# Hybrid encoder layer on eight cores: splitting of x interleaved pair by pair, fill work dealt out anew at the first softmax and the last heads, first transfers halved

## The diff under test

- The first two key chunks and the first tile of `xt` are loaded, split and waited for in halves of 512 columns. Ahead of the first product TensorE runs 18 matmuls of 512 columns over a tile of zeros.
- In the split of `x`, the steps of the squares, `comb` and the position factors come in another order, and one of the two squares on VectorE goes to ScalarE. The turn of 1/rms comes one position sum earlier. The splits of the first keys into hi and lo wait until the first query steps, and the copies of the position sums go ahead of them.
- The order of the steps from Q to the end of the first pair of heads, and in the last pair of heads, is another one: U, Q, G, F, A and G units lie in other places between scores, turns and weights times values.
- From the first turn of the heads' output to the second turn of x1, at most 3 chunks past the first of the next step with weights are made ahead. One more hi buffer is there until the first turn of the queries. The bias of the gates is laid out in two contiguous pieces, and the first is loaded later.

```diff
+NEAR = 3
+IDLE_TURNS = 18
-SQUARES_DVE = (HALVES - 2, HALVES - 1)
+SQUARES_DVE = (HALVES - 2,)
 ...
-    out = FIRST_KEYS + [("V", 0, 0), ("V", 0, 1), ("PS", 0), ("PS", 1), ("PS", 2), ("RT", 0), ("PS", 3), ("RT", 1), ("PS", 4)]
-    out += [("Q", 0, 0), ("AT", 0), ("Q", 0, 1), ("AT", 1)] + unit("U", 0) + unit("Q", 1) + [("QT", 0)]
-    out += unit("U", 1) + [("QT", 1), ("UT", 0)] + unit("G", 0) + [("UT", 1), ("V", 0, 2)] + unit("G", 1)
-    out += [("CH", 0), ("V", 0, 3), ("S", 0)] + unit("F", 0) + unit("F", 1)
+    out = FIRST_KEYS + [("V", 0, 0), ("V", 0, 1), ("PS", 0), ("PS", 1), ("RT", 0), ("PS", 2), ("RT", 1), ("PS", 3), ("PS", 4)]
+    out += [("Q", 0, 0), ("AT", 0), ("Q", 0, 1), ("AT", 1)] + unit("Q", 1) + [("QT", 0)]
+    out += [("U", 0, 0), ("QT", 1), ("U", 0, 1), ("U", 1, 0), ("U", 1, 1), ("G", 0, 0), ("UT", 0), ("G", 0, 1), ("UT", 1)] + unit("G", 1)
+    out += [("CH", 0), ("V", 0, 2)] + unit("F", 0) + [("S", 0), ("V", 0, 3)] + unit("F", 1)
     for p in range(PAIRS):
         a, b = 2 * p, 2 * p + 1
         if p == 0:
-            out += [("T", a, 0), ("S", b), ("T", a, 1)] + unit("G", 2)
+            out += [("T", a, 0), ("S", b), ("G", 2, 0), ("T", a, 1), ("G", 2, 1)]
         else:
-            out += [("V", p, 0), ("T", a, 0), ("S", b), ("T", a, 1), ("V", p, 1), ("V", p, 2)]
+            out += [("V", p, 0), ("T", a, 0), ("S", b), ("V", p, 1), ("T", a, 1), ("V", p, 2)]
 ...
-            out += [("oT", 0), ("V", p, 3), ("A", 0, 0), ("PV", a), ("T", b, 0), ("OS", a), ("A", 0, 1), ("ON", a),
-                    ("T", b, 1), ("A", 1, 0), ("PV", b), ("OS", b), ("G", 3, 0), ("ON", b)]
-    out += [("oT", 1), ("A", 1, 1), ("A", 0, 2), ("A", 0, 3), ("G", 3, 1), ("mT", 0), ("A", 1, 2), ("A", 1, 3)]
+            out += [("oT", 0), ("V", p, 3), ("A", 0, 0), ("A", 0, 1), ("PV", a), ("T", b, 0), ("OS", a), ("G", 3, 0),
+                    ("ON", a), ("T", b, 1), ("A", 1, 0), ("PV", b), ("OS", b), ("G", 3, 1), ("ON", b)]
+    out += [("oT", 1), ("A", 1, 1), ("A", 0, 2), ("A", 0, 3), ("A", 1, 2), ("mT", 0), ("A", 1, 3)]
 ...
-MAKES_CHUNKS = {_s: _after[0][-1] != "T" and _after[0] not in ("CH", "OS", "ON")
+MAKES_CHUNKS = {_s: (_after[0][-1] != "T" or _after[0] == "RT") and _after[0] not in ("CH", "OS", "ON")
 ...
-GATES = {("G", 1, 0): 0, ("V", 0, 3): 1, ("A", 1, 1): 2, ("G", 3, 1): 3}
+GATES = {("G", 1, 0): 0, ("V", 0, 2): 1, ("V", PAIRS - 1, 3): 2, ("A", 0, 2): 3}
 ...
-HI_POOL = [(64 + 4 * r, None, None) for r in range(HI_SLOTS)]
+HI_POOL = [(64 + 4 * r, None, None, None) for r in range(HI_SLOTS)] + [(184, None, None, ("QT", 0))]
 ...
 def makes_until(s):
 ...
+    if STEP["oT", 0] <= here < STEP["x1T", 1]:
+        after = next(FIRST[a] for a in SCHEDULE[here + 1:] if COUNT[a])
+        n = min(n, after + NEAR)
     return n
 ...
-            load_chunk(keys0)
-            for k in range(KT):
+            load_keys(0, 0)
+            for n in range(2):
+                sp.dma_start(xt_tiles[0][:, half(n)], xt[0][:, half(n)]).then_inc(x0_in[n], 16)
+            load_keys(1, 0)
+            for k in range(1, KT):
                 sp.dma_start(xt_tiles[k][:], xt[k]).then_inc(xt_in[k], 16)
-                if k == 0:
-                    load_chunk(keys1)
+                if k == 1:
+                    load_keys(0, 1)
+                    load_keys(1, 1)
 ...
                 load_chunk(j)
-                if n == 5:
+                if n == 9:
+                    sp.wait_ge(k_done, 4)
                     load_bias(0, gate_f)
 ...
                 # ScalarE
                 elif kind == "RT":
                     act.wait_ge(rstd_turned, c + 1)
                     nc.scalar.copy(rstd_row[:, half(c)], bank(c)).then_inc(rstd_ready, 1)
-                    for keys in KEYS_OF_HALF[c]:
+                elif s == ("Q", 0, 1):
+                    for keys in KEYS_OF_HALF[0] + KEYS_OF_HALF[1]:
                         keys_hi(keys)
 ...
             # VectorE, ahead of the schedule
             los_until(5)
             position_lo(0)
+            comb(1)
             los_until(6)
-            comb(1)
             position_lo(1)
             square_x(2)
             los_until(7)
+            position_lo(2)
             comb(2)
-            position_lo(2)
-            square_x(3)
             values_lo(("V", 0, 0))
             los_until(8)
+            position_lo(3)
             comb(3)
-            position_lo(3)
             los_until(9)
             position_lo(4)
 ...
                 # VectorE
-                elif s == ("PS", SUMS - 1):
-                    for keys in KEYS_OF_HALF[0] + KEYS_OF_HALF[1]:
-                        keys_lo(keys)
+                elif s == ("Q", 0, 0):
                     dve.wait_ge(gain_in, 16)
                     dve.wait_ge(a_done, SUMS + 1)
                     for n in range(2):
                         nc.vector.tensor_tensor(a_nat[:, half(n)], bank(4 + n), gain_mix[:, half(n)], ALU.mult)\
                             .then_inc(a_copied, 1)
+                elif s == ("U", 0, 0):
+                    for keys in KEYS_OF_HALF[0] + KEYS_OF_HALF[1]:
+                        keys_lo(keys)
 ...
+            pe.wait_ge(zeros_set, 1)
+            for _ in range(IDLE_TURNS):
+                nc.tensor.matmul(bank(0), zeros[:, 0:P], zeros[:], start=True, stop=True)
             first_keys()
```

More of the change, by code:

```diff
@@ L230, in homes @@
 def homes(pool, chunks):
-    free = {at: (-1 if step is None else STEP[step], event) for at, step, event in pool}
+    free = {at: (-1 if step is None else STEP[step], event) for at, step, event, _ in pool}
+    until = {at: len(SCHEDULE) if step is None else STEP[step] for at, _, _, step in pool}
     out = {}
     for j in chunks:
-        at = min(free, key=lambda a: free[a][0])
+        at = min((a for a in free if STEP[last_step(j)] < until[a]), key=lambda a: free[a][0])
         out[j] = (at, *free[at])
@@ L243 @@
 LAST_S, LAST_V = ("S", HEADS - 1), ("V", PAIRS - 1, 3)
-HI_POOL = [(64 + 4 * r, None, None) for r in range(HI_SLOTS)]
-RAW_POOL = [(88 + 4 * r, None, None) for r in range(RAW_SLOTS)]
-RAW_POOL += [(at, LAST_S, ("score_done", 2 * HEADS)) for at in (184, 188)]
-RAW_POOL += [(at, LAST_V, ("v_done", 4 * PAIRS)) for at in (8, 12, 16, 20)]
+HI_POOL = [(64 + 4 * r, None, None, None) for r in range(HI_SLOTS)] + [(184, None, None, ("QT", 0))]
+RAW_POOL = [(88 + 4 * r, None, None, None) for r in range(RAW_SLOTS)]
+RAW_POOL += [(at, LAST_S, ("score_done", 2 * HEADS), None) for at in (184, 188)]
+RAW_POOL += [(at, LAST_V, ("v_done", 4 * PAIRS), None) for at in (8, 12, 16, 20)]
 HI_HOME = homes(HI_POOL, range(N_CHUNKS))
@@ L252, in loads @@
 def loads(j):
-    return sum(RAW_HOME[i][0] == RAW_HOME[j][0] for i in RAW_HOME if i <= j)
+    return sum(RAW_HOME[i][0] == RAW_HOME[j][0] for i in RAW_HOME if 2 <= i <= j)
 def makes_until(s):
@@ L299, in encoder_layer @@
         h_lo = place("h_lo", 32 * K, [P, TT, KT, P], F32R)
-        w_hi_buf = {at: place(f"w_hi{at}", at * K, [P, CHUNK], F32R) for at, _, _ in HI_POOL}
-        w_raw = {at: place(f"w_raw{at}", at * K, [P, CHUNK]) for at, _, _ in RAW_POOL}
-        w_lo_buf = {at: place(f"w_lo{at}", at * K, [P, CHUNK], F32R) for at, _, _ in RAW_POOL}
+        w_hi_buf = {at: place(f"w_hi{at}", at * K, [P, CHUNK], F32R) for at, *_ in HI_POOL}
+        w_raw = {at: place(f"w_raw{at}", at * K, [P, CHUNK]) for at, *_ in RAW_POOL}
+        w_lo_buf = {at: place(f"w_lo{at}", at * K, [P, CHUNK], F32R) for at, *_ in RAW_POOL}
         xt_tiles = [place(f"xt_tile{k}", (144 + 4 * k) * K, [P, SEQ]) for k in range(KT)]
@@ L348, in encoder_layer @@
         o_nat = place("o_nat", 200 * K, [P, D])
+        zeros = place("zeros", 200 * K, [P, HALF], F32R)
         consts = place("consts", 204 * K, [P, 2 * P + 4 * HD])
@@ L426, in encoder_layer @@
         w_hi, w_lo, chunk_done = sem("w_hi"), sem("w_lo"), sem("chunk_done")
+        zeros_set, early_hi, early_lo = sem("zeros_set"), sem("early_hi"), sem("early_lo")
+        keys_in = [[sem(f"keys_in{c}_{n}") for n in range(2)] for c in range(2)]
+        x0_in = [sem(f"x0_in{n}") for n in range(2)]
         x_sq, x_inv = sem("x_sq"), sem("x_inv")
@@ L522, in load_bias @@
             def load_bias(n, gate):
-                sp.dma_start(gate[:], b_branch_gate[:, n * D:(n + 1) * D]).then_inc(bias_in[n], 16)
+                sp.dma_start(gate[:], b_branch_gate[n]).then_inc(bias_in[n], 16)
             def load_late():
@@ L543, in load_distance, with load_keys @@
                 load_bias(1, gate_a)
+            def load_keys(c, n):
+                sp.dma_start(w_raw[RAW_HOME[c][0]][:, half(n)], stream[STREAM_AT[c]][:, half(n)]).then_inc(keys_in[c][n], 16)
             sp.dma_start(cols[:], cols_in).then_inc(col_in, 16)
-            keys0, keys1, values = FIRST["K", 0, 0], FIRST["K", 1, 0], FIRST["V", 0, 0]
-            load_chunk(keys0)
-            for k in range(KT):
+            values = FIRST["V", 0, 0]
+            load_keys(0, 0)
[3 more added lines that the diff above has]
```

(83 more changed lines are left out.)

## What the kernel has to compute

```python
h = rmsnorm(x, g_mix)
u = h @ w_in                       # 1024 x 4096: fourier | q | k | v
y_f = fourier_mix(u_f) @ w_fourier_out     # real part of a 2-D DFT, positions x 128 channels
for each of 8 heads:               # two softmaxes of 64 channels per head
    a = softmax(q k^T / 8 - slope * |i - j|)       # a[0], a[1]
    o = (a[0] - lam * a[1]) @ v
y_a = (rmsnorm(o, g_subln) * 0.8) @ w_attn_out
gates = sigmoid(h @ w_branch_gate + b)
x += (gates[0] * y_f + gates[1] * y_a) @ w_o
h2 = rmsnorm(x, g_ffn);  x += (silu(h2 @ w_ffn_gate) * (h2 @ w_ffn_up)) @ w_ffn_down   # D_FF 2816
h3 = rmsnorm(x, g_ple);  x += sigmoid(h3 @ w_ple_gate) * (p @ w_ple_proj)
out = rmsnorm(x, g_final)
```

## Where the time went without the edit

| | before |
|---|---|
| time, median of 3 | 473.3 us (472.59 to 475.2) |
| profiled execution, its own time | 473.53 us |
| span of its slowest core | 471.7 us (cores 465.7 to 471.7) |
| TensorE matmul busy | 428.9 us, 91% |
| TensorE weight load busy | 365.5 us, 77% |
| VectorE busy | 321.0 us, 68% |
| ScalarE busy | 257.9 us, 55% |
| GpSimd busy | 27.3 us, 6% |
| moved by DMA | 92.05 MB, mean 195 GB/s |
| chain that ended last | TensorE 65%, VectorE 11%, DMA 10%, ScalarE 5%, GpSimd 4% |

### Profiler output for the unedited kernel

One profiled execution on the slowest core, in us unless ns is written; L12 is line 12 of the kernel. 1 busy time (PEld: TensorE's weight loads), 2 busy tenths in 40 slices (PEclk: granted clock), 3 DMA queues, 4 the chain that ended last, 5 costly groups with the idle time before them and its releaser, 6 DMA issues.

```text
span 471.7 us, 6362 instructions; the slowest of 8 cores (465.7 to 471.7 us)
## 1 busy us (share of the span) xinstructions
PE 428.9 (91%) x2392; PEld 365.5 (77%) x2392; DVE 321.0 (68%) x422; ACT 257.9 (55%) x356; POOL 27.3 (6%) x60
## 2 busy tenths in 40 slices
PE   1999748999969999999999999999879999999793
PEld 0889537789758888988999888978658888889682
DVE  2737788886598565245463365456897999878795
ACT  4665546666665343132433333356758978866583
POOL 0029200000000000000000000000000000000000
PEclk9999959999989999999999999999999999999898
DMA  7999736998876110021103103769999999999931
GB/s 217 333 325 331 195 94 191 311 283 283 204 241 181 48 31 15 1 89 46 44 1 87 48 1 108 217 162 316 337 300 300 325 327 334 322 315 340 335 121 46
DMA packets 25806, 92.05 MB, mean 195 GB/s; under 512 B 2992, under 2 KB 3248, under 8 KB 25776
## 3 DMA queue, kind: packets, MB, share of 16 engines
q1 hardware_dynamic: 25776, 91.64, 62.1%
HBM read 91.11 MB, written 0.52 MB: 194 GB/s over the span
## 4 chain that ended last, share of the span: by engine, by line
PE 65%; DVE 11%; DMA 10%; ACT 5%; POOL 4%; issue 3%; SPq 1%; POOLq 0%; ACTq 0%; DVEq 0%
PE banks L1109 58%; DVE w_lo L816 6%; DMA w_raw<-in_stream_dram 5%; PE banks L1283 3%; DMA xt_tile<-in_xt_dram 3%; PE banks L1132 2%; DMA x_tile<-in_x_dram 2%; ACT w_hi L646 2%; POOL x_rstd L584 2%; PE banks L1261 1%; DVE wt_lo L816 1%; DVE v L859 1%; POOL x_root L599 1%; POOL shifted L582 1%; POOL x_sign L596 1%
## 5 line engine op out<-in xcount | busy, mean ns | idle before, releaser
L816 DVE TENSOR_TENSOR w_lo<-w_raw,w_hi 128x1024 fp32r<-128x1024 f32 x148 | 174.3, 1220 | 27.8 <-ACT w_hi L646 26.8
L646 ACT CAST w_hi<-w_raw 128x1024 fp32r<-128x1024 f32 x148 | 149.5, 1051 | 26.7 <-DMA w_raw<-in_stream_dram 14.7
L1109 PE MATMUL banks<-w_hi,h_hi 128*128 128x256 f32 (+1 forms) x304 | 92.9, 306 | 2.6 <-DVE w_lo L816 2.6
L1109 PE MATMUL banks<-w_lo,h_hi 128*128 128x256 f32 (+1 forms) x304 | 92.0, 303 | 0.0
L1109 PE MATMUL banks<-w_hi,h_lo 128*128 128x256 f32 (+1 forms) x304 | 91.9, 302 | 0.0
L1109 PEld LDWEIGHTS banks<-w_hi,h_hi 128*128 128x128 f32 x304 | 58.5, 193 | 5.3 <-issue 2.2
L1109 PEld LDWEIGHTS banks<-w_hi,h_lo 128*128 128x128 f32 x304 | 58.6, 193 | 2.2
L1109 PEld LDWEIGHTS banks<-w_lo,h_hi 128*128 128x128 f32 x304 | 58.6, 193 | 1.9
L859 DVE SCALAR_TENSOR_TENSOR v<-banks,x_rstd,v 128x256 fp32r<-128x256 f32 x32 | 14.0, 479 | 41.7 <-ACT v L678 41.5
L678 ACT ACTIVATE v<-banks,x_rstd 128x256 fp32r<-128x256 f32 x32 | 13.4, 468 | 47.6 <-PE banks L1109 47.6
L1109 PE MATMUL banks<-h_hi,w_hi 128*128 128x512 f32 x96 | 38.0, 396 | 0.0
(11 more groups left out here) (211 smaller groups left out, 722.7 us busy)
## 6 DMA issues: line engine op xcount, KB each, us to landing
w_raw<-in_stream_dram SPq DMA_DIRECT2D x148, 512.0 KB, 9.2
xt_tile<-in_xt_dram SPq DMA_DIRECT2D x8, 512.0 KB, 12.7
x_tile<-in_x_dram SPq DMA_DIRECT2D x8, 512.0 KB, 15.5
gain_mix<-in_g_mix_dram SPq DMA_DIRECT2D x1, 512.0 KB, 18.2
gate_f<-in_b_branch_gate_dram SPq DMA_DIRECT2D x1, 512.0 KB, 22.1
distance<-const_distance_dram SPq DMA_DIRECT2D x1, 512.0 KB, 10.4
gate_a<-in_b_branch_gate_dram SPq DMA_DIRECT2D x1, 512.0 KB, 13.6
x_own<-in_x_dram SPq DMA_DIRECT2D x1, 512.0 KB, 3.3
```

The lines of the kernel that those rows point to most:

```text
L646: nc.scalar.copy(w_hi_buf[at][:], w_raw[RAW_HOME[j][0]][:]).then_inc(w_hi, 1)
L816: return nc.vector.tensor_tensor(dst, src, hi.bitcast(F32), ALU.subtract)
L1109: ins = nc.tensor.matmul(out_ap, a, b, start=first and q == 0, stop=last and q == 2)
```

## A guess before measuring

TensorE was taken as the bound, matmul-busy for 91% of the span, so only its idle stretches could give time: 4 us before 72 us and 2 us from 130 us, -6 us, 473.3 to 467.3, range 460 to 474.

## Measured

The kernel now needs 0.9% more time.

The changed kernel takes 478.07 us (median of 5, 475.6 to 478.71), the kernel before 473.02 us in the same comparison: the ratio is 1.009, with a 95% interval of 1.0056 to 1.0124. It is slower by 5 us by the medians, 4.3 us by the ratio, where 6 us of gain were forecast. The profiled execution took 478.07 us; its spans go from 466.6 to 476.1 us over the cores, where those of before went from 465.7 to 471.7 us. In the later runs, made in two further comparisons on two chips, some pairs of cores worked at a lowered granted clock (0.945 and under) in most executions of either kernel and set their times, so these runs are compared by the mean span of the cores with a granted clock of 0.97 or more, which for the kernel before is 466.5 and 466.6 us.

What follows compares the result with a forecast made beforehand.

Steps and rivals of the forecast that it cites:

- What the last heads gain is waited for later: 0 us: 325 to 350 us: TensorE idles 4.5 us, but the DMA stream sets the end, so gains there count 0 us.
- 4 us from the key splits: 60 to 72 us: moving four key splits and ScalarE's key casts behind the copied position sums gives 4 us.
- 2 us at the first softmax: 130 to 142 us, VectorE full: the dealt-out fill gives back half of TensorE's 3.7 us idle, 2 us.
- The strongest way to the other side: Moved key splits crowd VectorE, the first softmax's 3.7 us stall grows: about 477 us; slower given 0.14.
- The start, counted as 0 us: First x wait, 10.1 us: halved transfers and zero matmuls may bring first products some 2 us forward; counted as nothing.

## Review

### Why the prediction was wrong

**The main cause: the limit on chunks made ahead.** Between the first turn of the heads' output and the second turn of x1, about 303 to 355 us, ScalarE and VectorE may make no more than 3 chunks, counted from the first of the next step with weights (`after + NEAR` is where they stop, so that first chunk is one of the three). When the two kernels were first compared, the changed one was 2 us ahead at the start of this stretch on the mean of the cores, level at its end, and 2.9 us behind at the first turn of the gated products. Held by the limit, the two engines wait for the merged branches instead of making chunks (ScalarE 7.7 us, 1.5 us without the limit), and TensorE waits five times for a lo chunk, 6.3 us in all and up to 2.7 us at once, where it waits for none without the limit. Behind x1 seven chunks are left to make at once where the kernel before had four, and the stretch to the first gated turn takes 18.1 us on every core in place of 15.2. With the limit alone taken out of the changed kernel the mean span of the cores with a granted clock of 0.97 or more fell from 469.6 to 464.3 us, 5.3 us (5.1 us when each is set against the kernel before beside it), and the kernel was 2.2 us faster than the one before by this measure. The limit alone put into the kernel before cost 10.2 us. Everything else in the change is therefore worth about 2 us of gain in the mean span; the limit turns this into a loss. By the slowest core the gain is smaller: in the later comparisons the executions with all eight cores at that clock took 467.53 and 469.64 us without the limit, and 469.89 us in the kernel before. Beside the limit stands a wider spread of the cores, 2.7 of the 4.4 us by which the slowest core's span grew in the first comparison; its cause is open.

**"What the last heads gain is waited for later: 0 us."** This is the step that failed. The prediction read from a DMA share of 0.99 and a chunk that landed after 18.40 us that the stream of weights sets the end, so that nothing done from 325 to 350 us would count. It never priced the limit, which acts around that stretch and nowhere else, although its diff line was known: a term put at 0 us that cost 5.3 us. On the slowest core of the kernel before TensorE waits only once behind the second turn of x1, and the chain leads this wait back to that landing:

```profile
PE banks L1109 <- DVE gt_lo L816: 2.6, 1, 2.6
```

So of the 18.40 us from issue to landing 2.6 us were waited for, and seven of the eight cores show a wait of 0.5 to 2.6 us at this place. From the first to the last gated turn the kernel without the limit took 69.1 or 69.2 us on all its cores and the one with it 69.1 to 69.4 us, so what was lost ahead of it reached the end. The stream did cost something on some cores (69.4 to 73.5 us for this part in the kernel before, 69.2 to 71.1 us in the changed one when the two were first compared): there the changed kernel gained 0.9 us back on the mean, so the prediction's reading was right for a small part, but this was not enough to swallow the 2.9 us lost behind x1.

**"4 us from the key splits."** The prediction took this for moving four key splits from ahead of the copied position sums to behind them. The splits left the path as argued: the wait for the copied position sums fell from 4.8 to 0.3 us, and the sums were copied 2.9 us earlier on the mean of the cores. But the first scores came only 0.8 us earlier. The term was mis-sized, because it stopped at the end of its stretch: the next one, 72 to 108 us, was already at a DMA share of 0.92 before, and with Q, U and G products closer together and the 512 KB gate bias moved close to it (issued at 66.4 us in place of 34.3) it is at 0.96 on the slowest core. ScalarE's waits for chunks from 62 to 126 us rose from 2.2 to 4.4 us on the mean of the cores, and from 72 to 108 us TensorE idles 5.0 to 7.7 us where it idled 1.2 to 2.7, at a granted clock of 0.91 to 1.00 where it had 0.98 to 1.00. With that bias loaded earlier the first scores came about 2 us earlier, at 121.6 us on the mean of ten cores against 123.7 us on twelve of the same chip. What share the stream has in this, and what the lower clock, stays open. The spread of the first scores (121.4 to 129.0 us, where it was 123.5 to 126.7) is in the time of the slowest core, and more than half of it, 4.2 us, is there at GpSimd's last ratio, before this stretch.

**"2 us at the first softmax."** The prediction let the fill work dealt out anew give back half of a stall of 3.7 us. Right, and a little low: TensorE's idle 3.7 us from 130 to 142 us are gone, and the distance from the scores of the first pair to those of the second fell from 41.8 to 38.8 us on every core.

**What was not seen: the order in the later pairs.** In the pairs of heads after the first, a value product now stands between the scores of a pair's second head and the second turn of its first head. The score operation writes the tile that this turn reads, so it waits for the turn, 6.17 us in place of 0.92, and the value splits behind it on VectorE wait too. The Trainium skill's page "PSUM — Partial Sum Buffer" (section "Engine vs sequencer instructions") says that VectorE's queue is strictly first in, first out; the trace agrees, with the splits of that value product starting at 190.05 us, after the scores that were held up until 184.28 us. Each pair costs 55.27 us in place of 54.42. With the old order put back alone, the time from the first scores to the first turn of the heads' output fell by 1.7 us and the mean span by 2.0 us.

**"The strongest way to the other side", 477 us.** This was the case in which the moved key splits crowd VectorE and the stall of the first softmax grows. The time came out near it, but not in this way: no row shows TensorE waiting for the moved key splits, and the stall of the first softmax went away and did not grow.

**The start, counted as 0 us.** Right: the first real products came at 9.3 us in place of 9.7 us on the mean of the cores (7.9 in place of 10.1 us on core 1, 10.3 in place of 10.0 us on core 0), where some 2 us were thought possible, and GpSimd's last ratio came 0.5 us later. TensorE waits 4.5 us at the turn of 1/rms, where it waited 1.6 us.

### What to carry to other kernels

A limit on work made ahead is paid in the stretch in which it holds, as waits for pieces not yet made, and where the engines then have to make everything at once; look at both, and count the pieces left to make, before calling it free. A busy share near 1 of the stream does not say by itself who sets the end: look for a wait that ends with a landing, and at whether the time between two later marks stays the same when something ahead of them moves. When a step is moved between two others, look on each in-order engine for what now stands behind an operation that waits.

### What was not expected of the hardware

On some cores the first products run faster after the 18 matmuls over zeros. Four matmuls of 512 columns on the first tile of x, first in the kernel before, then in the changed kernel (core 1):

```profile
14.18 1.91 PE L1165 MATMUL banks<-h_lo,w_hi 128*128 128x512 f32 x4
```

```profile
11.56 1.09 PE L1220 MATMUL banks<-h_lo,w_hi 128*128 128x512 f32 x4
```

That is 0.48 us against 0.27 us for one, while the granted clock reads 1.00, the 2.4 GHz level, from 6 to 24 us on both: the granted clock of the records does not tell the two apart. But it is not so on all cores. Here is core 4 of the kernel before, without zeros, then core 2 of the changed kernel, with them:

```profile
13.25 1.08 PE L1165 MATMUL banks<-h_lo,w_hi 128*128 128x512 f32 x4
```

```profile
12.72 1.91 PE L1220 MATMUL banks<-h_lo,w_hi 128*128 128x512 f32 x4
```

In the changed kernel the granted clock from 12 to 24 us is 1.00 on four cores and 0.86 to 0.89 on the four on which TensorE idled longest between the zeros and the first product (1.8 to 3.6 us). On the mean of the cores 50 matmuls start in these 12 us in place of 47. Since the halved transfers changed in the same step, no run here shows what the zeros alone did; and the start was not on the path, so nothing of it is seen in the time.
